# w_in in two loads, scaling of w_q_b on GpSimd, gate chunks of w_ada ahead of w_out, and two norm steps reordered, in a diffusion layer on 8 cores

**Profiler page.** How to read it: one execution, slowest core, us unless ns; L and a number is a source line. 1 busy time by engine, 2 the same in 40 slices (tenths; PEclk the granted TensorE clock), 3 DMA queues, 4 the chain that set the end, 5 groups by cost and what they waited for, 6 DMA issues and landing times.

```text
span 1033.2 us, 14545 instructions; the slowest of 8 cores (1031.1 to 1033.2 us)
## 1 busy us (share of the span) xinstructions
PE 927.3 (90%) x4608; PEld 415.8 (40%) x4695; DVE 418.6 (41%) x595; ACT 486.0 (47%) x663; POOL 189.8 (18%) x203
## 2 busy tenths in 40 slices
PE   1467988967899999999969999999999999999996
PEld 1233442333444443433334444444444444444443
DVE  1145667843766676767643334211011121211102
ACT  3046765975799998888743444111111111111111
POOL 4222212000000001112222443111232100000232
PEclk9978998998999999999989999999999999999999
DMA  8955402997020340112091297996723155530232
GB/s 169 168 170 153 114 16 39 166 180 139 2 82 1 43 121 1 61 42 69 34 184 42 102 175 153 168 162 101 157 89 120 41 82 82 82 41 1 82 123 81
DMA packets 54008, 99.14 MB, mean 96 GB/s; under 512 B 3360, under 2 KB 31520, under 8 KB 53808
## 3 DMA queue, kind: packets, MB, share of 16 engines
q0 software_dynamic: 36752, 46.47, 30.9%
q1 hardware_dynamic: 17184, 51.73, 15.1%
HBM read 125.58 MB, written 16.78 MB: 138 GB/s over the span
## 4 chain that ended last, share of the span: by engine, by line
PE 81%; DMA 8%; issue 4%; ACT 3%; DVE 2%; POOL 1%; POOLq 0%; ACTq 0%; DVEq 0%; SPq 0%
PE ps L726 15%; PE ps L744 15%; PE ps L731 15%; PE ps L546 11%; PE ps L681 10%; DMA wsh<-w_ada 5%; PE ps L445 5%; DMA wring<-w_ada 3%; PE ps L703 3%; PE ps L648 2%; PE ps L587 1%; ACT PT L855 1%; PE ps L631 1%; PE ps L713 1%; PE ps L504 1%
## 5 line engine op out<-in xcount | busy, mean ns | idle before, releaser
L855 ACT ACTIVATE PT<-ps 128x1024 bf16<-128x1024 f32 x288 | 289.0, 1024 | 49.6 <-PE ps L546 39.2
L681 PE MATMUL ps<-PT,Vt 128*128 128x512 bf16 x550 | 167.2, 381 | 3.1 <-DVE catT L1059 1.5
L726 PE MATMUL ps<-h2T,wst 128*128 128x512 bf16 x690 | 166.0, 381 | 3.2 <-ACT h2T L866 2.4
L731 PE MATMUL ps<-h2T,wst 128*128 128x512 bf16 x692 | 165.2, 379 | 0.6
L546 PE MATMUL ps<-QT,KT 96*128 96x512 bf16 x512 | 155.0, 384 | 4.6 <-issue 0.8
L744 PE MATMUL ps<-wd,act 128*128 128x512 bf16 x690 | 151.5, 379 | 2.9 <-DVE act L1190 2.2
L872 ACT ACTIVATE sg<-ps 128x512 f32<-128x512 f32 x88 | 52.6, 598 | 215.2 <-PE ps L726 215.2
L1190 DVE TENSOR_TENSOR act<-sg,ps 128x512 bf16<-128x512 f32 x88 | 60.5, 687 | 208.9 <-PE ps L731 206.3
L1053 DVE RECIPROCAL denS<-ps 64x128 f32<-64x128 f32 x128 | 111.7, 919 | 46.1 <-PE ps L681 45.2
L744 PEld LDWEIGHTS ps<-wd,act 128*128 128x128 bf16 x704 | 68.8, 98 | 85.7 <-issue 3.1
L726 PEld LDWEIGHTS ps<-h2T,wst 128*128 128x128 bf16 x704 | 68.9, 98 | 85.3 <-issue 4.3
(11 more groups left out here) (166 smaller groups left out, 733.9 us busy)
## 6 DMA issues: line engine op xcount, KB each, us to landing
wst<-w_gate POOLq DMA_DIRECT2D x10, 1024.0 KB, 12.7
wst<-w_up POOLq DMA_DIRECT2D x10, 1024.0 KB, 17.0
xst<-x SPq DMA_DIRECT2D x16, 512.0 KB, 6.5
wring<-w_ada POOLq DMA_DIRECT2D x4, 2048.0 KB, 30.7
p7x<-x SPq DMA_DIRECT2D x16, 512.0 KB, 4.6
x1s<-p7x SPq DMA_DIRECT2D x16, 512.0 KB, 2.9
p7x<-x1s SPq DMA_DIRECT2D x16, 512.0 KB, 4.1
out<-p7x SPq DMA_DIRECT2D x15, 512.0 KB, 2.9
```

Source lines behind the costliest of these rows:

```text
L681: m = e.matmul(pb(4 + u % 2), lhsT=Vt[:, kt, h, :], rhs=PT[i % 3][:, j * 512:(j + 1) * 512], start=kt == 0, stop=kt == 17)
L726: m = e.matmul(pb(6), lhsT=wst[k % 2][0][:, kc, fi * 128:(fi + 1) * 128], rhs=h2T[:, kc, tok:tok + 512], start=kc == 0, stop=kc == 7)
L731: m = e.matmul(pb(7), lhsT=wst[k % 2][1][:, kc, fi * 128:(fi + 1) * 128], rhs=h2T[:, kc, tok:tok + 512], start=kc == 0, stop=kc == 7)
L855: e.activation(out=PT[i % 3][:], in_=pb2((i % 2) * 2), func=AF.Exp).then_inc(a_exp, 1)
```

**Starting point.**

| what | us |
|---|---|
| time, median of 3 runs | 1037.28 (1037.21 to 1073.9) |
| the profiled execution | 1034.76 |
| its span on the slowest core | 1033.2 |
| TensorE busy with matmuls | 927.3 (90%) |
| ScalarE busy | 486.0 (47%) |
| VectorE busy | 418.6 (41%) |
| GpSimd busy | 189.8 (18%) |

**Reference program.**

```python
mod = silu(c) @ w_ada + b_ada
sh_m, sc_m, gt_m, sh_f, sc_f, gt_f = split(mod, 6)
h = rms_norm(x, g_pre_mix) * (1 + sc_m) + sh_m
u_f, q_a, kv_a, kr_raw = split(h @ w_in, [512, 768, 896])
kn, v = mla_keys_values(kv_a, g_kv_a, w_kv_b)      # 256 context tokens get keys and values too
q = rms_norm(q_a, g_q_a) @ w_q_b                    # 8 heads, 64 + 32 rotary
attn = softmax([qn, rope(qr)] @ [kn, rope(kr)].T * 96 ** -0.5) @ v
four = einsum(fft2(u_f).real, w_fourier)            # 4 groups of 128 channels
y = concat([four, attn]) @ w_out
x = x + gt_m * rms_norm(y, g_post_mix)
h2 = rms_norm(x, g_pre_ffn) * (1 + sc_f) + sh_f
x = x + gt_f * rms_norm((silu(h2 @ w_gate) * (h2 @ w_up)) @ w_down, g_post_ffn)
# per core: x 2048 x 1024, w_in 1024 x 960 as laid out, w_ada 1024 x 6144, d_ff 2816
```

**Patch.** The list of the start is reordered. TensorE does `q`, `kv`, `kr` and three of the four `u` projections before `C`; two of these banks move, so the transposes of tiles 4 and 5 wait for them. Both rotary sums of block 0 now stand ahead of `S 2`, the scaling of tiles 4 and 5. w_in comes in two loads, columns 512 to 959 first, and VectorE scales the two parts one after the other. The scaling of w_q_b and w_kv by the norm gains (`W`) goes from VectorE to GpSimd. SyncE waits for w_q_b and w_kv before it loads the rest of x. The loads of the two gate chunks of w_ada are issued ahead of those of w_out and w_f. In `SEQ` the event `y` (now the matmuls alone) is split from `Y` (the squares on ScalarE, the root and residual on GpSimd, the scaling by the root on VectorE); for tiles 6 and 7 `Y` stands behind `T 3` and `S 5`. `X 6` and `S 6` stay behind `Y 6`, now after `T 3`. The last down tile is multiplied by the gate before its root is known, and root and residual follow in one operation for each half.

```diff
@@ -47,8 +47,8 @@
-    q = [("y", 6), ("y", 7), ("T", 0), ("T", 1), ("T", 2), ("T", 3), ("S", 4), ("S", 5), ("X", 6), ("S", 6), ("F", 0), ("T", 4), ("X", 7), ("S", 7),
-         ("F", 1), ("T", 5), ("F", 2), ("T", 6), ("y", 8), ("F", 3), ("T", 7), ("F", 4)]
+    q = [("y", 6), ("y", 7), ("T", 0), ("T", 1), ("S", 4), ("T", 2), ("T", 3), ("S", 5), ("Y", 6), ("Y", 7), ("X", 6), ("S", 6), ("F", 0), ("T", 4),
+         ("X", 7), ("S", 7), ("F", 1), ("T", 5), ("F", 2), ("T", 6), ("y", 8), ("Y", 8), ("F", 3), ("T", 7), ("F", 4)]
     last = {k: max(n for n, x in enumerate(SETS) if x[0] == k) for k in range(12)}
...
@@ -60,7 +60,7 @@
             if t < 16:
-                q.append(("y", t))
+                q += [("y", t), ("Y", t)]
             if t in (16, 18, 20, 22):
...
@@ -98,11 +98,11 @@
     ev = [("X", 0), ("X", 1), ("R", 0), ("S", 0), ("X", 2), ("X", 3), ("R", 1), ("S", 1)] + [("t", i) for i in range(4)] + [("A", 0)]
-    ev += [("q", 0, 0), ("q", 0, 1), ("kv", 0), ("C", 0), ("u", 0, 0), ("u", 0, 1), ("kr", 0), ("nq", 0), ("u", 0, 2), ("Nq", 0), ("nk", 0),
-           ("u", 0, 3), ("Nk", 0), ("W", 0), ("X", 4), ("X", 5), ("R", 2)]
+    ev += [("C", 0), ("u", 0, 0), ("kr", 0), ("q", 0, 0), ("q", 0, 1), ("u", 0, 1), ("kv", 0), ("u", 0, 2), ("W", 0), ("nq", 0), ("u", 0, 3),
+           ("Nq", 0), ("nk", 0), ("Nk", 0)]
     b = queries(0)
-    ev += b[:2] + [("S", 2)] + b[2:4] + [("X", 6), ("X", 7), ("R", 3)] + b[4:5] + [("t", 4)] + b[5:6] + [("S", 3), ("t", 5)] + b[6:]
-    ev += [("X", 8), ("X", 9), ("R", 4), ("t", 6), ("t", 7)]
+    ev += b[:2] + [("X", 4)] + b[2:4] + [("X", 5), ("R", 2)] + b[4:5] + [("S", 2), ("X", 6)] + b[5:6] + [("X", 7), ("R", 3)] + b[6:7]
+    ev += [("S", 3), ("t", 4)] + b[7:] + [("t", 5), ("X", 8), ("X", 9), ("R", 4), ("t", 6), ("t", 7)]
     todo = keys(0)
...
@@ -144,14 +144,15 @@
-    ev = [x for x in FRONT if x[0] != "C"]
-    at = ev.index(("u", 0, 1)) + 1
-    return ev[:at] + [("C", 0)] + ev[at:]
+    first = [("q", 0, 0), ("q", 0, 1), ("kv", 0), ("kr", 0), ("u", 0, 0), ("u", 0, 1), ("u", 0, 2), ("C", 0), ("u", 0, 3)]
+    ev = [x for x in FRONT if x not in first]
+    at = ev.index(("A", 0)) + 1
+    return ev[:at] + first + ev[at:]
...
-FILLS = [e for e in FRONT_PE if e[0] in ("A", "C", "kr", "u", "nq", "nk", "br", "bq", "bk", "bv")]
+FILLS = [e for e in FRONT_PE if e[0] in ("A", "kr", "u", "nq", "nk", "br", "bq", "bk", "bv") and e != ("u", 0, 2)]
...
@@ -301,6 +303,8 @@
     before = {key: FILLS[i - 3] for i, key in enumerate(FILLS) if i >= 3}
+    bank["u", 0, 2], bank["C", 0] = 0, 1
     for g in range(5):
...
@@ -409,8 +413,6 @@
                 e.wait_ge(v_ada, 1)
-            elif kind == "C":
-                e.wait_ge(v_bias, 1)
             elif kind == "nq":
...
@@ -442,6 +444,8 @@
                     e.wait_ge(v_wp, kc + 1)
+                if key == ("u", 0, 0):
+                    e.wait_ge(v_wpu, kc + 1)
                 m = e.matmul(pb(b, t), lhsT=w[:, kc, c0:c0 + 128], rhs=xT[g % 2][:, kc, 0:t], start=kc == 0, stop=kc == 7)
...
@@ -453,6 +457,10 @@
                     e.wait_ge(v_t if i % 2 else a_t, i // 2)
+                if i == 4:
+                    e.wait_ge(a_u, 2)
+                if i == 5:
+                    e.wait_ge(v_bias, 1)
                 for kc in range(8):
...
@@ -807,6 +815,8 @@
                 e.wait_ge(p_u, 4 * g + c + 1)
+                if g == 0 and c == 0:
+                    e.wait_ge(v_bias, 1)
                 e.activation(out=UT[:, c, g * 512:(g + 1) * 512], in_=pb(bank[ev]), func=AF.Identity, bias=biasc[:, c, 0:1]).then_inc(a_u, 1)
...
@@ -856,7 +866,7 @@
         for kind, n in SEQ:
-            if kind == "y":
+            if kind == "Y":
                 ynorm(n)
...
@@ -917,7 +927,10 @@
                 for kc in range(8):
-                    e.tensor_scalar(out=wp[:, kc, :], in0=win[:, kc, :], scalar1=Acol[:, 0, kc:kc + 1], scalar2=None, op0=ALU.mult).then_inc(v_wp, 1)
+                    e.tensor_scalar(out=wp[:, kc, 512:960], in0=win[:, kc, 512:960], scalar1=Acol[:, 0, kc:kc + 1], scalar2=None, op0=ALU.mult).then_inc(v_wp, 1)
+                e.wait_ge(l_winu, 16)
+                for kc in range(8):
+                    e.tensor_scalar(out=wp[:, kc, 0:512], in0=win[:, kc, 0:512], scalar1=Acol[:, 0, kc:kc + 1], scalar2=None, op0=ALU.mult).then_inc(v_wpu, 1)
             elif kind == "C":
...
@@ -925,12 +938,6 @@
                 e.wait_ge(v_bias, 1)
-            elif kind == "W":
-                e.wait_ge(l_wq, 32)
-                e.wait_ge(l_small, 64)
-                for rc in range(2):
-                    e.tensor_scalar(out=wqb[:, rc, :], in0=wqb[:, rc, :], scalar1=gqc[:, rc:rc + 1], scalar2=SCALE, op0=ALU.mult, op1=ALU.mult).then_inc(v_wq, 1)
-                e.tensor_scalar(out=wkv[:], in0=wkv[:], scalar1=gkvc[:, 0:1], scalar2=None, op0=ALU.mult).then_inc(v_wkv, 1)
             elif kind == "kr":
...
@@ -1190,7 +1197,8 @@
                 q = (n % 2) * 2
-                e.wait_ge(g_zrs, n + 1)
+                if n < 15:
+                    e.wait_ge(g_zrs, n + 1)
                 if n < 2:
...
@@ -1198,12 +1206,16 @@
                 else:
-                    e.wait_ge(l_p8x[1], 128)
                     for nh in range(2):
                         sl = slice(nh * 512, (nh + 1) * 512)
-                        e.scalar_tensor_tensor(out=p8o[1][:, sl], in0=pb(q + nh), scalar=rstd2[:, q:q + 1], in1=G2[:, sl], op0=ALU.mult, op1=ALU.mult).then_inc(v_zt, 1)
-                        e.wait_ge(v_zt, 16 + nh)
-                        e.tensor_tensor(out=p8o[1][:, sl], in0=p8o[1][:, sl], in1=p8x[1][:, sl], op=ALU.add).then_inc(v_zo, 1)
+                        e.wait_ge(a_zsq, 2 * n + nh + 1)
+                        e.tensor_tensor(out=p8o[1][:, sl], in0=G2[:, sl], in1=pb(q + nh), op=ALU.mult).then_inc(v_zt, 1)
+                    e.wait_ge(l_p8x[1], 128)
+                    e.wait_ge(v_zt, 17)
+                    e.wait_ge(g_zrs, n + 1)
+                    for nh in range(2):
+                        sl = slice(nh * 512, (nh + 1) * 512)
+                        e.scalar_tensor_tensor(out=p8o[1][:, sl], in0=p8o[1][:, sl], scalar=rstd2[:, q:q + 1], in1=p8x[1][:, sl], op0=ALU.mult, op1=ALU.add).then_inc(v_zo, 1)
...
@@ -1212,7 +1224,8 @@
         load_ada(0, wsc, l_sc)
-        e.dma_start(out=win[:], in_=win_d.rearrange("(kc p) n -> p kc n", p=128)).then_inc(l_win, 16)
+        e.dma_start(out=win[:, :, 512:960], in_=winv[:, :, 512:960]).then_inc(l_win, 16)
+        e.dma_start(out=win[:, :, 0:512], in_=winv[:, :, 0:512]).then_inc(l_winu, 16)
         load_ada(1, wsh, l_sh)
...
@@ -1232,6 +1245,12 @@
                     e.tensor_scalar(out=wpc[:, kc, :], in0=win[:, kc, 768:960], scalar1=Acol[:, 1, kc:kc + 1], scalar2=None, op0=ALU.mult).then_inc(g_wpc, 1)
+            elif kind == "W":
+                e.wait_ge(l_wq, 32)
+                e.wait_ge(l_small, 64)
+                for rc in range(2):
+                    e.tensor_scalar(out=wqb[:, rc, :], in0=wqb[:, rc, :], scalar1=gqc[:, rc:rc + 1], scalar2=SCALE, op0=ALU.mult, op1=ALU.mult).then_inc(g_wq, 1)
+                e.tensor_scalar(out=wkv[:], in0=wkv[:], scalar1=gkvc[:, 0:1], scalar2=1.0, op0=ALU.mult, op1=ALU.mult).then_inc(g_wkv, 1)
             elif kind == "nk" and ev[1] == 0:
...
@@ -1261,13 +1280,13 @@
         load_ada(3, wring[1], l_wa[1])
-        e.wait_ge(p_bq, 16)
-        e.dma_start(out=wout[:], in_=wout_d.rearrange("(kc p) n -> p kc n", p=128)).then_inc(l_wout, 16)
-        e.dma_start(out=wf[:], in_=wf_d.rearrange("d (g m) -> d g m", g=4)).then_inc(l_wf, 16)
         e.wait_ge(p_ada, 3)
...
         load_ada(5, wring[1], l_wa[1])
+        e.wait_ge(p_bq, 16)
+        e.dma_start(out=wout[:], in_=wout_d.rearrange("(kc p) n -> p kc n", p=128)).then_inc(l_wout, 16)
+        e.dma_start(out=wf[:], in_=wf_d.rearrange("d (g m) -> d g m", g=4)).then_inc(l_wf, 16)
...
```

More of the change, by code:

```diff
@@ L295, in build @@
     wuv = wu_d.rearrange("(kc p) n -> p kc n", p=128)
+    winv = win_d.rearrange("(kc p) n -> p kc n", p=128)
     wdv = wd_d.rearrange("(fc p) n -> p fc n", p=128)
@@ L346, in sem @@
         return st.enter_context(nc.semaphore(name))
-    l_cvec, l_ident, l_small, l_win, l_sc, l_sh, l_wq, l_csc, l_wout, l_wf, l_wdn, l_kr, l_rq = [
-        sem(n) for n in ("l_cvec", "l_ident", "l_small", "l_win", "l_sc", "l_sh", "l_wq", "l_csc", "l_wout", "l_wf", "l_wdn", "l_kr", "l_rq")]
+    l_cvec, l_ident, l_small, l_win, l_winu, l_sc, l_sh, l_wq, l_csc, l_wout, l_wf, l_wdn, l_kr, l_rq = [
+        sem(n) for n in ("l_cvec", "l_ident", "l_small", "l_win", "l_winu", "l_sc", "l_sh", "l_wq", "l_csc", "l_wout", "l_wf", "l_wdn", "l_kr", "l_rq")]
     l_x = [sem("l_x%d" % i) for i in range(5)]
@@ L363, in build @@
     p_ada, v_ada, v_acol, p_gate, v_gsum, v_gate = [sem(n) for n in ("p_ada", "v_ada", "v_acol", "p_gate", "v_gsum", "v_gate")]
-    v_wp, g_wpc, v_shb, p_bias, v_bias, v_wq, v_wkv = [sem(n) for n in ("v_wp", "g_wpc", "v_shb", "p_bias", "v_bias", "v_wq", "v_wkv")]
```

(5 more changed lines are left out.)

**Predicted.** The prediction took the kernel to be bound by TensorE, with the change acting in four places where it waits: 6, 12, 4 and 1 us, together 23 us, giving 1014 us, range 1006 to 1026.

**Outcome.** New time over old: 0.9932, so faster.

The changed kernel takes 1028.94 us (median of 5 runs, 1027.74 to 1031.39), against 1037.21 us before in the same runs (1034.68 at the least). The ratio is 0.9932, 95% interval 0.991 to 0.9953: 7 to 8 us faster, where 23 us were forecast. The one time of 1073.9 us of the kernel before comes from an execution in which the cores were disturbed, and is left out of the ratio. The profiled execution of the changed kernel took 1030.53 us.

The account below looks back on a forecast made before the run.

Parts of the forecast that it names:

- The start: Kernel start up to attention: an earlier first query expansion was to save 6 us, carried to the start of attention.
- can start near 63: Kernel start: the first query expansion, at 71.28 us before, was to start near 63 with the scaling given to GpSimd.
- take a little back: Kernel start: two rotary sums now ahead of the scaling of tile 4 were to cost a little of the gain.
- The gate chunks: Attention: first w_ada gate chunk some 15 us earlier relative to use, ending an 11.4 us wait and 1.5 us low clock; 12 us.
- just in time: Attention: the second gate chunk was to land about 237 in old time, with its use near 241.
- The start of the feed-forward part: After attention: first projection near 526 instead of 532.41, its activation then behind squares and the norm of tile 6's residual; 4 us.
- The end: Last down tile: multiplying by the gate before its root is known was to save 1 us.
- The strongest way to a slower kernel: GpSimd becomes the start's chain, delaying block 1 by 8 us; late second gate chunk restores the wait: 1045 us; slower 0.03.

**Why the prediction was wrong.**

I forecast 1014 us, 23 below the kernel before, in four sums: 6 at the start, 12 at the gate chunks, 4 at the start of the feed-forward part, 1 at the end. The kernel took 1028.94 us, 8.3 less (ratio 0.9932). The way was right, the size was not.

**The main cause of the measured gain** is the order of the loads: with the two gate chunks of w_ada ahead of w_out, and nothing else changed, the kernel took 1027.65 us against 1038.24 (ratio 0.9908, 0.9886 to 0.9929). TensorE no longer waits 11.4 us (core 0) for the first chunk in the attention loop; attention ended at 503.4 us in place of 512.2. The other parts of the change together added nothing to this that the runs can tell.

**The start: 6 us forecast, none there.** The step that failed is that the first query expansion "can start near 63" and that the rotary sums "take a little back". The expansion started at 67.6, 3.1 us earlier than before and not 8. One reason is that the last `u` projection got the PSUM bank of the rotary key, and that waits for a table that lands at 57; with the rotary key projected later, so that the last `u` projection got another bank, the expansion started at 66.3. What still stood in front of it there was that projection (3.3 us) and a wait of 3.2 us for the norm of the queries (core 7); no run reached the 63. The second rotary sum, now ahead of the scaling of tile 4, took all of the 3.1 us: with that scaling put back in front of it, attention began at 170.3 us, with the changed order at 173.7, and in the kernel before at 173.1. With the whole start undone it began at 172.7, and the time was 1029.65 us, no slower within the noise. I had read the operations in order but priced the sum as if GpSimd were free. It is part of the path: tile 4, then the load of tile 9, then block 1.

**The gate chunks: 12 us forecast, 8.8 alone and about 6 in the changed kernel.** The forecast that both chunks come without a wait held. The first landed 10.3 us earlier than before (225.1 against 235.4) and not 15, which was still 1.5 us ahead of its use; it was used 62.8 us after the start of attention before and 52.7 after. The second landed at 237.5, as forecast, and was used at 243.0. The step that failed is that its use was called just in time, as if its gate needed nothing else: I followed the chunk and not the other loads. Two bias rows and a gain row, issued after the first gate, landed in 10.5 and 15.0 us and not in 3.7 and 4.8 (core 0), because w_out was now being loaded beside them. VectorE waited 11.6 us, the first matmuls of the Fourier part (step 68 of the attention loop) came 4.1 us late, and TensorE ran on for some steps at a clock of 0.80, 2.4 us more. With w_out held until the rows had landed, all of this was gone, attention ended at 500.4 us in place of 506.9, and the kernel took 1024.69 us (ratio 0.9874): in that kernel the stretch gave the 12 us (attention began 0.6 us later than before and ended 11.8 us earlier).

The Trainium skill's page "DMA: Bandwidth & Descriptors", section "Issuing engines are not separate DMA queues", says that loads started by SyncE and by GpSimd run on the same 16 DMA engines and interleave. The trace agrees: the gain row took 15.0 us beside w_out and 6.1 us without it.

**The start of the feed-forward part: 4 us forecast, up to 3 us lost.** The first gate projection did come earlier, 13.9 us after the end of attention and not 18.8: 4.9 us, where 6.4 were forecast. The step that failed is the reading of what stands behind it. I counted the squares on ScalarE ahead of the activation (6.4 us earlier, less about 2.4, made the 4), and not the scaling of tile 6 (`S 6`) on VectorE ahead of the product, with two residuals of 2.35 us on GpSimd in front of its root. The traces show that this cost more than the 2.4: of the lead of 4.9 us over the kernel before, 1.1 was left at the second gate projection, which waits for the activation, and none at the second up projection, which waits for the product and started 1.3 us later than before, counted from the end of attention. The second up projection itself then ran at low clock on five of eight cores. The third gate projection started 31.2 us after the end of attention, 28.1 before. With the first gate and up set ahead of the norm of tile 6, its squares and its scaling both, it was 26.4 (all medians over the cores). How the 4.8 us between the two orders are shared by squares and scaling was not tested apart.

The page "PSUM — Partial Sum Buffer" of the Trainium skill, section "Engine vs sequencer instructions", states that the queues of ScalarE, VectorE and GpSimd are strictly first in, first out. The trace agrees in both places: the product stood ready at 530.0 and ran at 533.58 behind `S 6`, and three denominators stood behind the gate that waited 11.6 us.

**The end: 1 us forecast, 1.7 measured** (7.7 us from the last matmul to the end before, 6.0 after).

**The strongest way to a slower kernel** named GpSimd as the chain of the start and the second chunk as the new wait. Both places were right in kind: GpSimd did set the start, but attention began 0.6 us later than before and not 8, and the new wait was for the rows and not for the chunk.

**What to carry to other kernels.**

A load moved behind others is not free: list everything that is issued while it runs, with its time to land in a busy and in an idle stretch, and hold the load back until the urgent small ones have landed. Where each engine walks a fixed list, follow a moved operation on every engine to the next one behind it that TensorE needs; here the norm of one tile, with its squares ahead of an activation and its scaling ahead of a product, cost more than the move had won. And look for the last wait of a stretch before adding gains up: 3 us won at the start were mostly gone at the next wait.

**What the runs showed of the hardware.**

Loads by SyncE took two to three times as long beside a load of w_out by GpSimd. 256 KB landed in 10.5 us, against 3.7 in the kernel before and 4.6 with w_out held; 512 KB in 15.0 us, against 4.8 and 6.1 (all on core 0). It need not be w_out: the same row for the first gate, issued at 202 to 203 us beside other loads by GpSimd (a chunk of w_ada, and w_out too in the kernel before), took 14.8 us before, 15.9 in the changed kernel and 18.4 with w_out held, but nothing waited for it.

A short wait of TensorE cost more than its length. It stood 3.4 us at step 68 (core 0); the granted clock was 0.74 in the 7 us that hold this wait and 0.80 in the 8 us behind them, and the eight groups that followed took 12.3 us in place of 9.9. With the wait away the clock was 1.00 and then 0.89 in these stretches.
